# Five re-orderings in a two-block transformer kernel: weight cuts, turned scores, the delta rule's start, its inverse and its last state

## The edit

Five parts, none of which changes what is computed.

1. The remainders of `pg`'s last two groups move on DVE from `per_layer` into the site of `f2d0` and `f2d1`, ahead of the four `x_tok` adds.
2. Attention: PE projects two blocks of the gate, then block 2, the 8 transposes of the first token tile, block 3, the 16 transposes of the second. ACT copies only the first tile's two pieces, DVE the second tile's four. The rows of w_out are permuted so that the recurrence's four groups come first in `abo` and the attention's last.
3. Delta rule, start: one filler step (`until ... "cq0"`) and with it `begin_c(1)` stand before the decays; on ACT the exponential of a_log stands beside the other exponential, ahead of Ln, so that one table load goes.
4. Levels: P and Q are made only for the half of the columns that a doubling changes (64 of 128), read and subtracted with a stride, in runs of 2^n.
5. `states(1)` steps ahead of `out(0)`; `out` yields after each pair of heads; in `out(1)` groups 4 and 5 of `cwo` are cut early.

```
 def drive_c(decays, front, states, out, rows, filler, finished):
+    until(filler, finished, "cq0")
     weave(decays, filler, finished)
...
-    weave(beside(out(0), states(1)), filler, finished)
+    weave(beside(states(1), out(0)), filler, finished)
...
+        def halves_of(x, n, second):
+            return x.rearrange("p h (b a s) -> p h b a s", a=2, s=2 ** n)[:, :, :, second, :]
...  PE, mixer_ab
-                project("abg", h_pair, KD, range(4), S, "abg")
+                project("abg", h_pair, KD, range(2), S, "abg")
+                gate = take(("abg", 2), S, "abg", 2)
                 for it in range(TT):
+                    for k in range(KD):
+                        tile("abg", k, 2 + it, halves(gate)[:, it, :], h_pair, k == 0, k == KD - 1,
+                             *(("abg", 2) if it and k == KD - 1 else ()))
...
-                pe.wait_ge(*S["ab", "t", 1, 12])
+                pe.wait_ge(*S["ab", "t", 0, 4])
+                pe.wait_ge(*V["ab", "t", 1, 12])
...  PE, levels (Q; P is made the same way from v.Xt and T1)
-                                four(("c_Q", c, n), mm_of(lambda j: v.T1[:, j, :], lambda j: v.Xt[:, j, :]),
-                                     V, "c_xt", c, n)
+                                q_ = packed("c_Q", "c_xt")
+                                for j in range(4):
+                                    mm = pe.matmul(q_[:, j, :, :], v.T1[:, j, :], Xt[:, j, :, :], start=True, stop=True)
+                                mm.then_inc(*M("c_Q", c, n))
...  ACT and DVE, mixer_c's filler and start
-                        begin_c(i - 1)
+                        if i > 2:
+                            begin_c(i - 1)
...
                 begin_c(0)
+                begin_c(1)
                 evacuate("cab", 0)
...  ACT, out
+                    for i, _ in enumerate(head_norm(("co", half), scale=1.0)):
+                        if half and i == 0:
+                            act.wait_ge(*V["c_out", 2])
+                            round_weights(group_at("cwo", 5))
+                        yield
...  DVE
+                if sec in ("f2d0", "f2d1"):
+                    cut_weights(limit(group_at(f"pp{sec[-1]}", 1)))
...
+                    ts(ab.sc[:, h:h + 4, c0:c0 + P], heads_of(whole(("ab", "t", 1, 4 * i))), 1.0, ALU.mult,
+                       "ab", "t", 1, 4 * i)
...
-                                tt(v.Xt, v.Xt, four("c_Q", c, n), ALU.subtract, "c_xt", c, n)
+                                tt(Xt, Xt, packed("c_Q"), ALU.subtract, "c_xt", c, n)
...
             def per_layer(l):
                 sec = f"pg{l}"
-                cut_weights(limit(group_at(f"pp{l}", 1)))
```

More of the change, by code:

```diff
@@ L356, in build @@
         if name in mixer_out and k >= KD - ahead_of[name]:
-            slots = range(BASE_SLOTS, CUT_SLOTS)
+            slots = (BASE_SLOTS + k - KD + ahead_of[name],)
         elif name not in wide:
@@ L1081, in front, with packed @@
                                 pe.wait_ge(*V["c_xt", c, n - 1])
+                                def packed(key, freed):
+                                    return take((key, c, n), V, freed, c, n, pool="chain")[:, 0:T].rearrange(
+                                        "p (h b s) -> p h b s", h=4, s=2 ** n)
+                                T1, Xt = halves_of(v.T1, n, 0), halves_of(v.Xt, n, 1)
                                 if n < LEVELS - 1:
-                                    four(("c_P", c, n), mm_of(lambda j: v.Xt[:, j, :], lambda j: v.T1[:, j, :]),
-                                         V, "c_Xn", c, n)
-                                four(("c_Q", c, n), mm_of(lambda j: v.T1[:, j, :], lambda j: v.Xt[:, j, :]),
-                                     V, "c_xt", c, n)
+                                    p_ = packed("c_P", "c_Xn")
+                                    for j in range(4):
+                                        mm = pe.matmul(p_[:, j, :, :], v.Xt[:, j, :], T1[:, j, :, :], start=True, stop=True)
+                                    mm.then_inc(*M("c_P", c, n))
+                                q_ = packed("c_Q", "c_xt")
+                                for j in range(4):
+                                    mm = pe.matmul(q_[:, j, :, :], v.T1[:, j, :], Xt[:, j, :, :], start=True, stop=True)
+                                mm.then_inc(*M("c_Q", c, n))
                             yield
@@ L1545, in mixer_ab @@
                 exps(1)
+                for h in range(0, 8, 4):
+                    act.wait_ge(*M["ab", "t", 0, h])
+                    go(ab.sc[:, h:h + 4, 0:P], heads_of(whole(("ab", "t", 0, h))), ACT.Copy, "ab", "t", 0, h)
                 act.wait_ge(*V["ab_ga"])
@@ L1555, in mixer_ab @@
                     copy_out("abg", m, two_of(ab.bg, m), ACT.Gelu_apprx_tanh)
[L1556 to L1562, removed]
                 round_weights(min(limit(end_of["abg", 2]), group_at("abo", 3)))
@@ L1603, in decays @@
                     go(cc.eg, cc.gsum, ACT.Abs)
+                    go(col[0:8, 40:41], vcol("c_a_log", rows=8), ACT.Exp)
                     go(cc.eg, cc.eg, ACT.Exp, scale=-1.0)
-                    go(cc.eg, cc.eg, ACT.Ln, bias=one_col[0:8, :])
-                    go(col[0:8, 40:41], vcol("c_a_log", rows=8), ACT.Exp, "c_a")
+                    go(cc.eg, cc.eg, ACT.Ln, "c_a", bias=one_col[0:8, :])
                     yield
@@ L1680, in out @@
                 def out(half):
-                    yield from head_norm(("co", half), scale=1.0)
+                    for i, _ in enumerate(head_norm(("co", half), scale=1.0)):
+                        if half and i == 0:
+                            act.wait_ge(*V["c_out", 2])
+                            round_weights(group_at("cwo", 5))
+                        yield
                     for j in range(4 * half, 4 * half + 4, 2):
@@ L2209, in mixer_ab @@
                 stt(cv, cv, 1.0, ab.pad[:, :, 0:T], ALU.add, ALU.mult, "ab_ratio")
+                for i, (h, jt) in enumerate((h, jt) for jt in range(TT) for h in range(0, 8, 4)):
+                    c0 = P + P * jt
+                    dve.wait_ge(*M["ab", "t", 1, 4 * i])
+                    ts(ab.sc[:, h:h + 4, c0:c0 + P], heads_of(whole(("ab", "t", 1, 4 * i))), 1.0, ALU.mult,
+                       "ab", "t", 1, 4 * i)
                 cut_weights(min(limit(end_of["abg", 0]), group_at("abo", 3)))
@@ L2338, in out @@
                     h0 = 4 * half
-                    yield from head_norm(("co", half))
+                    for i, _ in enumerate(head_norm(("co", half))):
+                        yield
+                        if half and i == 0:
+                            cut_weights(group_at("cwo", 5))
                     for j in range(0, 4, 2):
@@ L2530, in matrices @@
     out["abx"], out["abg"] = w[:, 768:1280], w[:, 1280:1792]
-    out["abo"] = i["ab_w_out_2"][0][np.concatenate([perm, np.arange(512, 1024)])]
+    out["abo"] = i["ab_w_out_2"][0][np.concatenate([np.arange(512, 1024), perm])]
     w = i["c_w_in_2"][0]
```

26 lines of the change are left out of this document (15 added, 11 removed).

## What the kernel has to compute

```
for i in range(2):
    x = layer_norm(a * x + 0.5 * swiglu(x, wg1[i], wu1[i], wd1[i]))
    y = mixer_ab(x) if i == 0 else mixer_c(x)
    x = layer_norm(a * x + y)
    x = layer_norm(a * x + 0.5 * swiglu(x, wg2[i], wu2[i], wd2[i]))
    x = x + sigmoid(x @ ple_wg[i] + ple_bg[i]) * (p[i] @ ple_wp[i])

mixer_ab: proj = x @ w_in                     # q, k, v of 8 heads; bx and the gate bg, 512 wide
          ya = sliding-window attention with sinks(q, k, v)
          yb = rg_lru(conv4(bx)) * gelu(bg)   # a linear recurrence over the tokens
          return concat(ya, yb) @ w_out
mixer_c:  q, k, v = silu(conv4(x @ w_qkv)); q, k normalised; z = x @ w_z
          beta = sigmoid(x @ w_b); g = -exp(a_log) * softplus(x @ w_a + dt_bias)
          o = gated delta rule in two chunks of 128 tokens, 8 heads of 128:
              u = (I + strictly lower(k beta k^T * decay))^-1 (v beta), w likewise
              per chunk: v_new = u - w S;  o = q S + attn v_new;  S = S * decay + k^T v_new
          return (rms_norm(o) * silu(z)) @ w_out
```

## The kernel as it stood

| | |
|---|---|
| time, median of three runs | 2463.63 us (2459.51 to 2464.55) |
| profiled execution | 2464.68 us, of which the span is 2462.9 us |
| PE busy | 2242.8 us, 91% |
| DVE busy | 1529.3 us, 62% |
| ACT busy | 1160.3 us, 47% |
| weights moved | 745 transfers of 512 KB |

### Its profile

The page is one execution under the profiler, slowest core; times in us unless marked ns, Lnnn a source line. Parts: engine busy times, 40 slices in busy tenths (PEclk is TensorE's granted clock), DMA queues, the critical chain, the costliest instruction groups (busy, mean ns, idle before and its releaser), DMA issues.

```text
span 2462.9 us, 36993 instructions
## 1 busy us (share of the span) xinstructions
PE 2242.8 (91%) x15006; PEld 2054.6 (83%) x15006; DVE 1529.3 (62%) x1994; ACT 1160.3 (47%) x1499; POOL 11.0 (0%) x24
## 2 busy tenths in 40 slices
PE   2988989998997989999999979998999799889997
PEld 2977988987986988998997869986997699869985
DVE  6665558775755648775555766546555676657544
ACT  2454535553444535653443664434443644435443
POOL 0000000000000000000000000000000000000000
PEclk9998989999997989999999989998999889989998
DMA  7753635765653634655655337543654321125550
GB/s 284 258 178 141 206 107 193 231 224 185 220 203 116 212 109 164 212 184 159 226 185 170 112 130 243 180 154 140 203 184 142 113 86 54 50 86 210 185 190 19
DMA packets 109912, 409.28 MB, mean 166 GB/s; under 512 B 12304, under 2 KB 12304, under 8 KB 108208
## 3 DMA queue, kind: packets, MB, share of 16 engines
q1 hardware_dynamic: 107568, 392.22, 46.9%
q0 software_dynamic: 2176, 14.71, 1.6%
HBM read 405.83 MB, written 1.05 MB: 165 GB/s over the span
## 4 chain that ended last, share of the span: by engine, by line
PE 77%; DVE 13%; ACT 5%; issue 3%; DMA 1%; DVEq 0%; ACTq 0%; SPq 0%
PE psum L606 16%; PE psum L607 16%; PE psum L608 15%; PE psum L679 5%; PE psum L681 5%; PE psum L680 5%; PE psum L1017 3%; DVE work L1741 3%; DVE cut_lo L1784 3%; ACT work L1211 2%; DVE work L1752 2%; ACT cut_hi L1220 1%; DVE x_tok L1741 1%; DVE work L1748 1%; PE psum L651 1%
## 5 line engine op out<-in xcount | busy, mean ns | idle before, releaser
L1784 DVE TENSOR_TENSOR cut_lo<-raw,cut_hi 128x1024 fp32r<-128x1024 f32 x649 | 780.1, 1222 | 476.6 <-ACT cut_hi L1220 474.9
L606 PE MATMUL psum<-h_hi,cut_hi 128*128 128x256 f32 x3328 | 974.8, 293 | 62.3 <-DVE cut_lo L1784 40.3
L607 PE MATMUL psum<-h_lo,cut_hi 128*128 128x256 f32 x3328 | 964.2, 290 | 0.0
L608 PE MATMUL psum<-h_hi,cut_lo 128*128 128x256 f32 x3328 | 962.9, 289 | 0.0
L1220 ACT ACTIVATE cut_hi<-raw 128x1024 fp32r<-128x1024 f32 x649 | 665.2, 1053 | 468.6 <-PE psum L608 252.4
L606 PEld LDWEIGHTS psum<-h_hi,cut_hi 128*128 128x128 f32 x3328 | 661.8, 199 | 77.3 <-issue 50.7
L607 PEld LDWEIGHTS psum<-h_lo,cut_hi 128*128 128x128 f32 x3328 | 661.7, 199 | 1.4 <-issue 1.4
L608 PEld LDWEIGHTS psum<-h_hi,cut_lo 128*128 128x128 f32 x3328 | 660.3, 198 | 0.0
L679 PE MATMUL psum<-cut_hi,g_hi 128*128 128x512 f32 x656 | 260.8, 398 | 7.7 <-DVE cut_lo L1784 2.8
L681 PE MATMUL psum<-cut_hi,g_lo 128*128 128x512 f32 x656 | 259.5, 396 | 0.0
L680 PE MATMUL psum<-cut_lo,g_hi 128*128 128x512 f32 x656 | 259.2, 395 | 0.0
(11 more groups left out here) (162 smaller groups left out, 1855.8 us busy)
## 6 DMA issues: line engine op xcount, KB each, us to landing
raw<-in_stream SPq DMA_DIRECT2D x745, 512.0 KB, 4.3
work<-in_ln_rows POOLq DMA_DIRECT2D x6, 1024.0 KB, 5.3
work<-in_tab POOLq DMA_DIRECT2D x2, 1664.0 KB, 7.1
work<-in_tabc POOLq DMA_DIRECT2D x1, 1088.0 KB, 5.3
x_tok<-in_x POOLq DMA_DIRECT2D x1, 1024.0 KB, 10.1
work<-in_taba POOLq DMA_DIRECT2D x1, 1024.0 KB, 5.0
out<-x_tok SPq DMA_DIRECT2D x1, 1024.0 KB, 3.9
work<-in_c_row SPq DMA_DIRECT2D x1, 512.0 KB, 3.8
```

Source lines behind the costliest of these rows:

```text
L606: pe.matmul(out, hi, pair[0][:, k, :], start=first, stop=False)
L607: pe.matmul(out, hi, pair[1][:, k, :], start=False, stop=False)
L608: third = pe.matmul(out, lo, pair[0][:, k, :], start=False, stop=last)
L1784: dve.tensor_tensor(cut_lo[slot_of[n]], raw[s % RAW_SLOTS][:, :, :], cut_hi[slot_of[n]].bitcast(F32), ALU.subtract).then_inc(*LO(n))
```

## A guess before measuring

PE, busy 91% of the span, was taken as the bound. From the profiled 2464.7 us, -11.8 - 4.5 - 11.7 - 2.4 - 8.3 = -38.7 gave 2426 us, with 2403 to 2451 to hold 8 in 10.

## Timing with the edit

The kernel now needs 1.8% less time.

The changed kernel takes 2419.35 us (median of four runs, 2418.48 to 2421.44) against 2463.8 us before (four runs as well, one more than in the table of the kernel before); the ratio of the means is 0.9824, with a 95% interval of 0.9807 to 0.9841. That is 44 us less; 2426 were forecast, with 2403 to 2451 as the range. Its profiled execution has a span of 2418.1 us.

The account below looks back on a forecast made before the run.

Parts of the forecast that it names:

- The clock's share: pg, products behind the two gaps: another 4.5 us (1.8 + 2.7) if the clock stays up.
- the high end: pg: -15 us, if the half-clock start of the second half's products goes too.
- PE still stands there, so the cold clock stays: Attention, before `abo`: gain 4.5 us from its earlier start, nothing added for a faster clock.
- about 3.5: Delta rule's start: PE stands once more, about 3.5 us, for the decays' small transposes.
- its high end of 2.9: Levels, second half: PE's five gaps, 2.9 us in all, wait for DVE; shorter subtracts could close them.
- half the columns' price: Rival, levels: PE goes by columns, 352 instructions at half of 0.113 us, 19.7 us more, 2406 us; chance 0.10.
- the strided streams: Rival, levels: strided reads slow PE; at 0.25 us per instruction the kernel would take 2474 us; chance 0.05.
- a load that goes with the stationary operand's columns and not with its rows: Levels: load estimated at 107 ns for 128 columns whatever moves, so PE saves nothing at 64 columns.
- The 1.71 us shrink: `cwo`: early cuts of groups 4 and 5 shrink the 1.71 us wait and cold products after it, about 2.7 us.
- the step on `out(1)`: Last state: ACT's square root waits, reciprocal about 0.9 us later, PE may stand 0.6 us for its broadcast.
- the rival of low ends: All parts: what is late next stands close behind each wait, and the clock returns slowly; 2447 us, chance 0.20.
- the two stages that were forecast at 0: First block with f1d0, not touched, and first half of the heads: each forecast to gain 0 us.

Follow-up runs that it names:

- part 4 alone: The kernel before with only P and Q made and subtracted for half the columns (64 of 128); ratio 0.9990 (0.9976 to 1.0004).
- DVE's side alone: The kernel before with PE making all 128 columns of P and Q and DVE subtracting only the 64 that change; ratio 0.9997 (0.9984 to 1.0010).
- the swap: The kernel before with only states(1) ahead of out(0) and the yields in out, cwo cut as before; ratio 0.9983 (0.9970 to 0.9996).
- without the swap: The kernel before with only cwo's groups 4 and 5 cut early, order of states(1) and out(0) as before; ratio 0.9989 (0.9977 to 1.0001).

## Afterwards

### Why the prediction was right, and where its steps failed

**Part 1** (-11.8, got -13.4): both waits went as worked out, and so did the products behind them. The clock's share was too small by what layer 0's second half gave, 1.5 us; I had kept it for the high end.

**Part 2** (-4.5, got -6.2): two steps were wrong. "PE still stands there, so the cold clock stays" failed: PE stands 1.30 us in front of `abo` instead of 2.27, and the clock was 1.00 behind it, worth about 2 us, in all four kernels that shortened or removed this wait, and also in one that didn't. So the 2 us may be partly luck. And what releases the values isn't DVE's last copy but ACT's GELU, which frees the bank, so that PE starts on them 2.3 us later than forecast (1422.9 against 1420.6, on the clock of the trace before). It didn't matter, since the recurrence's first difference ended last: PE starts `abo` at 1431.08, which is 1431.8 on that clock (forecast 1431.5).

**Part 3** (-11.7, got -12.2, in the whole change and alone): right, with the wait left over (3.3 against "about 3.5") and what releases it.

**Part 4** (-2.4, got -3.1): right in its mechanism, and a little above its high end of 2.9. The row of the table isn't its measure: 1.7 of the 2.9 us there lie in front of the levels (the granted clock was 1.00 against 0.77 from the 12900th to the 13000th matmul), and 1.9 us of the levels fall in the last stage. From the 13010th to the 13349th matmul, which are the second half's levels, the whole change gained 3.1 us, part 4 alone 3.2 and DVE's side alone 3.0. The rivals of half the columns' price and of the strided streams fall with the 0.113 us and the 0.42 us. Why PE's spacing is the same at half the columns isn't shown. The reason given, a load that goes with the stationary operand's columns and not with its rows, doesn't fit every row: the small transposes above load 128 columns too, of 8 rows, and come 0.06 us apart (six in 0.51 us, the last one's 0.20 off).

**Part 5** (-8.3, got -7.4): the table's -8.7 looks better by luck, as 1.9 us of it are part 4's last levels and 0.6 went again behind `cwo`. From the 13349th to the 13525th matmul the change gained 7.4 us. The state's product came 6.0 us earlier (forecast 6.3). "The 1.71 us shrink" failed: 1.79 us stand there. They stand after the 54th of the row product's 96 products, while before it was the 48th. The last four groups go through PE not one after the other, but each output piece takes three products of each group in turn, so that PE wants group 6 six products behind group 4, about 1.4 us. With the swap, which brings PE earlier, cutting 4 and 5 early only moved the wait to group 6 and made it 1.8 us instead of 3.2; without the swap 0.3 us are left there. Against that, the step on `out(1)`, where PE was to stand 0.6 us for a late reciprocal, failed too: there is no such wait; 0.5 us more stand at `out(0)`'s.

The second half of the rival of low ends was what happened in places (a chain of ACT behind the 16 us, the bank of the gate behind the copies, group 6 behind group 4), but each stood further back than its low end assumed.

By the traces the change gave 6 us more than the 38.7 forecast. About 3.5 us of them are clock, in parts 1 and 2, which the prediction had at nothing or kept for the high end, and 1.5 us lie in the two stages that were forecast at 0.

### What to carry to other kernels

A long wait is worth what the next one behind it leaves; walk each engine's own order to find that one. Give what the clock returns behind a wait a range of its own: the same products behind the same 2.27 us went at 0.66 in one execution and at 1.00 in another. Where PE's instructions come as far apart at 64 columns as at 128, fewer columns give PE nothing, but what reads them on another engine gets shorter. Before cutting weights earlier, look in which order PE takes the groups: if it wants four within a few products, cutting two of them moves the wait and doesn't remove it.

### What the runs showed of the hardware that was not expected

The same untouched instructions run at different granted clocks in different executions. The experiments above show it behind `cwo` (0.65 to 1.00), in the delta rule (0.69 and 0.87) and in front of the row product (0.66 and 1.00), in the last two also with the same waits ahead of it; what decides it stays open. It holds in the first block as well. The stretch from 850 to 900 us, first block, in the kernel before and in the changed one:

```profile
850.00:900.00 50.00, 42.89 (x294) 40.58 (x293) 24.69 (x30) 16.52 (x22) 0.00 (x0) 0.81 0.44 147
```

```profile
850.00:900.00 50.00, 42.20 (x312) 39.29 (x311) 26.01 (x31) 18.70 (x25) 0.00 (x0) 0.91 0.45 148
```

There the changed kernel gained 5.6 us, and just ahead of 220 us it lost 3, with the same instructions. Over the first block the profiled executions of the experiments lie between 4.1 us ahead of the kernel before and 3.0 us behind it. Differences of a few us between whole runs are of that size, and only the stage's own rows tell such parts apart.
